# Experts' weights loaded in whole 2 MB buffers instead of halves, for twelve of sixteen pairs

## The chip, the cores and the metric

The kernel runs on one core of a Trainium2 chip. The metric is the device time of one execution, in microseconds; the median of several runs is compared. The core's engines are called PE (TensorE, matmul), PEld (its weight loads), DVE (VectorE), ACT (ScalarE), POOL (GpSimd) and SP (SyncE, which here only issues DMAs). 16 DMA engines move data between HBM and SBUF, the on-chip memory of 128 partitions.

## The reference, cut to what matters

Two transformer blocks run one after the other. The first has two layers of feed-forward, retention and differential attention. The second has a modulated mixer (chunk MLP, attention over latents and context, a gated scan) and then a mixture of experts. The change touches only the experts: 256 tokens, 1024 features, 32 experts in 4 groups, two experts chosen for each token.

```python
def hier_moe(h, w_grp, b_grp, w_exp, b_exp, w1, w3, w2):
    ...
    def expert_block(args):
        xb, e = args
        return (jax.nn.silu(xb @ w1[e]) * (xb @ w3[e])) @ w2[e]

    out = lax.map(expert_block, (buf.reshape(n_blocks, MOE_BLOCK, d), blk_expert)).reshape(-1, d)
    y = jax.ops.segment_sum(out[dest] * gate_sorted[:, None], tok_sorted, num_segments=n_tok)
```

Each expert has three fp32 matrices of 1024 x 512 values, 2 MB each: gate (w1), up (w3) and down (w2). All 32 are computed, for up to 64 tokens each, so 201 MB of weights are read once in this stage.

## The kernel before

The whole program is one stream of weights that SP requests in order, with the other engines behind it. The stage of the experts comes last, from about 1288 us (its first weights) to the end.

**Pairs and units.** The experts are taken two at a time, 16 pairs (PAIRS). A pair has six matrices (BIG_SLOTS = 6): gate of both experts, up of both, down of both, each [128 partitions x 4096 fp32], so 16 KB a partition. Such a matrix is called a unit. They go round a ring of nine buffers (RING_SLOTS = 9): six in `ring`, one in `con`, two in `arena`. Three pairs are a turn (TURN = 3): 18 units, the ring twice. TURNS = 5 turns make 15 pairs; the last pair, 15, stands after the loop.

**Loads.** Each unit is loaded as two halves q = 0, 1 of 1 MB (8 KB a partition), each with its own semaphore in `big_full`. `big` (L589) issues one, `again` (L593) first waits until the matmuls that read the same half of the unit nine places earlier are done (`big_done`). `units` (L598) sets the order: for the two experts' matrices of one part first both halves 0, then both halves 1. As the ring has nine slots and a part two units, the slots of a part's two units are freed by different parts. The first nine units need no such wait; they are issued as the earlier projections free their memory.

**TensorE.** For each pair `pair` (L1275) runs gate_or_up for the gate, 16 scatter matmuls of the pair before, gate_or_up for up, the gather of the next pair's tokens and a few transposes; then `down` (L1299). Each of gate, up and down is 32 matmuls of 128 x 512 for q = 0 and q = 1 together: 16 after the wait for both experts' halves 0 (L1266, L1305), 16 after the wait for halves 1. `pairs` (L1320) has the body of three pairs in a loop of five turns, and pair 15 behind it. What a wait compares with is computed by big_count, in the loop from a register. After pair 15's up part TensorE reads a value that says whether an expert has over 64 tokens and branches (L1341); with these inputs it takes the branch in which only `finish` is left.

**Order.** SP issues in program order, so a wait on SP holds back all later loads. TensorE likewise takes its instructions in order.

Of the kernel before, what the change touches and what calls it, by code (L numbers as in the profile page):

```python
# [98 lines left out]
BIG = 4096  # L99
BIG_SLOTS = 6  # L100
RING_SLOTS = 9
TURN = 3
TURNS = (E // 2 - 1) // TURN
BIG_HALF = BIG // 2
USES = [E // 2 * BIG_SLOTS // RING_SLOTS + (b < E // 2 * BIG_SLOTS % RING_SLOTS) for b in range(RING_SLOTS)]
# [103 lines left out]
def build(nc, stream_ffn, stream_in, stream_out, stream_mod, stream_in2, stream_out2, stream_expert,  # L209
# [4 lines left out]
    with ExitStack() as ctx:  # L214
# [3 lines left out]
        def sem(name):  # L218
            return ctx.enter_context(nc.semaphore(name))
# [12 lines left out]
        def cut(tensor, at, *shape):  # L232

            n = int(np.prod(shape))
            piece = tensor[:, at:at + n]
            if len(shape) == 1:
                return piece
            names = "abcd"[:len(shape)]
            sizes = dict(zip(names[1:], shape[1:]))
            return piece.rearrange(f"p ({' '.join(names)}) -> p {' '.join(names)}", **sizes)  # L240
# [21 lines left out]
        def parts(name, byte, *shape):  # L262
# [141 lines left out]
        big_full = [slot_full[reused[x]] if x in reused else quarter_loaded[quarters[x]] if x in quarters else next(new_full)  # L404
                    for x in range(2 * RING_SLOTS)]
        big_before = [FIRST_FILLS[reused[x]] if x in reused else 16 if x in quarters else 0 for x in range(2 * RING_SLOTS)]
# [29 lines left out]
        pair_turned, hidT_ready, selT_ready, down_ready, ye_ready, big_done, experts_done, out_ready = (  # L436
            sem(x) for x in ("pair_turned", "hidT_ready", "selT_ready", "down_ready", "ye_ready", "big_done", "experts_done", "out_ready"))

        def big_slot(u, b, *shape):

            tensor, at = BIG_AT[(u * BIG_SLOTS + b) % RING_SLOTS]
            return cut(tensor, at, *shape)

        def big_landed(u, b, q):

            return 2 * ((u * BIG_SLOTS + b) % RING_SLOTS) + q

        def big_count(pass_, i, u, b, q):

            at, again = (u * BIG_SLOTS + b) % RING_SLOTS, (u * BIG_SLOTS + b) // RING_SLOTS  # L450
            return pass_ * (16 * USES[at]) + i * 32 + (big_before[2 * at + q] + 16 * again + 16)

        def big_used(unit, q):

            return 4 * (unit // 2) + 2 * q + unit % 2 + 1

        PASS_DONE = PAIRS * BIG_SLOTS * 2
        TURN_DONE = TURN * BIG_SLOTS * 2
# [50 lines left out]
        def _(sp):  # L509
# [83 lines left out]
            def again(pass_, i, unit, q):  # L593
                sp.wait_ge(big_done, pass_ * PASS_DONE + i * TURN_DONE + big_used(unit - RING_SLOTS, q))
                u, b = divmod(unit, BIG_SLOTS)
                big(i * TURN + u, u, b, q)

            def units(first, end):  # L598
                return [(unit, q) for stage in range(first // 2, (end + 1) // 2) for q in range(2) for unit in (2 * stage, 2 * stage + 1)
                        if first <= unit < end]  # L600

            def experts(pass_):
                for unit, q in units(RING_SLOTS, 2 * RING_SLOTS):
                    again(pass_, 0, unit, q)
                with sp.Fori(1, TURNS) as i:
                    for unit, q in units(0, 2 * RING_SLOTS):
                        again(pass_, i, unit, q)
                for unit, q in units(0, BIG_SLOTS):
                    again(pass_, TURNS, unit, q)

# [14 lines left out]
            with sp.If(sp.value_load(most[0:1, 0:1], min_val=0, max_val=SEQ) > CAP):  # L625
                with sp.Fori(1, PASSES) as pass_:
                    sp.wait_ge(big_done, pass_ * PASS_DONE)
                    for unit, q in units(0, RING_SLOTS):
                        u, b = divmod(unit, BIG_SLOTS)
# [9 lines left out]
        def _(pe):  # L639
# [463 lines left out]
            for i in range(2):  # L1103
                for step in range(6):
                    for hh in range(2):
                        rows = slice(64 * hh, 64 * hh + 64)
                        cols = slice((2 * i + hh) * 64, (2 * i + hh) * 64 + 64)
                        to, at = ps[rows, 6 + hh], i * SEQ
# [15 lines left out]
            for i in range(2):  # L1124
                for t in range(2):
                    for hh in range(2):
                        head = 2 * i + hh
                        at = (2 * i + t) * P
# [56 lines left out]
            for i in range(2):  # L1185
                for j in range(4):
                    at = 8 * i + 2 * j
# [70 lines left out]
                pe.matmul(to, ye_hi[:, o * P:o * P + P], selT, start=False, stop=False)  # L1258
                return pe.matmul(to, ye_lo[:, o * P:o * P + P], selT, start=False, stop=last_pair and o % 2 == 1)

            def gate_or_up(pass_, i, u, part):

                pe.wait_ge((hidT_ready, selT_ready)[part], pass_ * PAIRS + i * TURN + u + 1)
                for q in range(2):
                    for e in range(2):
                        pe.wait_ge(big_full[big_landed(u, 2 * part + e, q)], big_count(pass_, i, u, 2 * part + e, q))  # L1266
                    for c in range(4 * q, 4 * q + 4):
                        for e in range(2):
                            rows = slice(CAP * e, CAP * e + CAP)
                            last = pe.matmul(ps[rows, 4 + part, 0:FE], xs[:, c, rows], big_slot(u, 2 * part + e, C, FE)[:, c],  # L1270
                                             start=c == 0, stop=c == C - 1)
                            if c % 4 == 3:
                                last.then_inc(big_done, 1)

            def pair(pass_, i, u, more_pairs=True):  # L1275

                n = pass_ * PAIRS + i * TURN + u
                pe.wait_ge(xs_ready, n + 1)
                pe.wait_ge(xs_rest_ready, n + 1)
                gate_or_up(pass_, i, u, 0)  # L1280
                pe.wait_ge(selT_ready, n + 1)
                pe.wait_ge(ye_ready, 2 * n + 2)
                for o in range(C):
                    scatter(o, False)
                gate_or_up(pass_, i, u, 1)
                if more_pairs:
                    gather(n + 1, 0)
                pe.wait_ge(e_hid_ready, n + 1)
                for f in range(FE // P):
                    last = pe.transpose(ps[:, 4, f * P:f * P + P], e_hid[:, f * P:f * P + P], ident)  # L1290
                last.then_inc(pair_turned, 1)
                if more_pairs:
                    gather(n + 1, 1)
                pe.wait_ge(sel_gate_ready, n + 1)
                for t in range(2):
                    last = pe.transpose(ps[:, 5, t * P:t * P + P], sel_gate[:, t], ident)
                last.then_inc(pair_turned, 1)

            def down(pass_, i, u, more_pairs=True):  # L1299

                n = pass_ * PAIRS + i * TURN + u
                pe.wait_ge(hidT_ready, n + 2)
                for q in range(2):
                    for e in range(2):
                        pe.wait_ge(big_full[big_landed(u, 4 + e, q)], big_count(pass_, i, u, 4 + e, q))  # L1305
                    for half in range(2):
                        if q == 0 and more_pairs:
                            pe.wait_ge((xs_ready, xs_rest_ready)[half], n + 2)
                        for f in (2 * q, 2 * q + 1):
                            for e in range(2):  # L1310
                                rows = slice(CAP * e, CAP * e + CAP)
                                w = big_slot(u, 4 + e, FE // P, D)
                                last = pe.matmul(ps[rows, 6 + half, 0:512], hidT[:, f, rows], w[:, f, half * 512:half * 512 + 512],  # L1313
                                                 start=f == 0, stop=f == FE // P - 1)
                                if half == 1 and f == 2 * q + 1:
                                    last.then_inc(big_done, 1)
                        if q == 1 and half == 0:
                            last.then_inc(down_ready, 1)

            def pairs(pass_):  # L1320
                for half in range(2):
                    gather(pass_ * PAIRS, half)
                with pe.Fori(0, TURNS) as i:
                    for u in range(TURN):
                        pair(pass_, i, u)
                        down(pass_, i, u)
                pair(pass_, TURNS, 0, False)

            def finish(pass_):
                down(pass_, TURNS, 0, False)  # L1330
                pe.wait_ge(selT_ready, (pass_ + 1) * PAIRS + 1)
                for o in range(C):
                    if o % 4 == 0:
                        pe.wait_ge(ye_ready, (pass_ + 1) * PAIRS * 2 + 1 + o // 4)
                    last = scatter(o, True)
                    if o % 2 == 1:
                        last.then_inc(experts_done, 1)
# [2 lines left out]
            pe.wait_ge(most_ready, 1)  # L1340
            with pe.If(pe.value_load(most[0:1, 0:1], min_val=0, max_val=SEQ) > CAP):  # L1341
                with pe.Fori(1, PASSES) as pass_:
                    down(pass_ - 1, TURNS, 0, False)
                    pe.wait_ge(ye_ready, pass_ * (PAIRS * 2) + 2)
                    pairs(pass_)
                finish(PASSES - 1)
# [1353 lines left out]
```

## Time and profile before

| | |
|---|---|
| median of 3 runs | 1801.39 us (1801.21 to 1801.52) |
| profiled execution | 1802.41 us |
| its span, first to last instruction | 1800.50 us |
| granted TensorE clock, mean | 0.993 |
| PE busy in the span | 1752.2 us (97%) |
| DMA moved in the span | 425.81 MB, mean 237 GB/s |

The span is what the profiler recorded of one execution; the profiled execution's time is 1.91 us longer. The profile's slices are 45 us each: a digit is the busy share in tenths, and the rows for DMA and GB/s say how busy the 16 DMA engines were and what they moved.
### The profile page before, as it was taken

The page shows a single profiled execution, that of the slowest core. Times are in us where ns is not written, and L with a number is a line of the kernel's source. Part 1 is how long each engine was busy: PE and PEld are TensorE (multiplying, and loading weights), DVE is VectorE, ACT ScalarE, POOL GpSimd, SP SyncE. Part 2 cuts the span into 40 slices and gives each one's busy share as a digit, 9 for nine tenths or more (in the row PEclk, how much of TensorE's full clock was granted, in tenths as well). Part 3 has the DMA queues.
Part 4 walks back from the last instruction along what each step waited for, and adds up shares of the span by engine and source line. Part 5 has one row for each costly group of instructions (what it writes and reads, how often), then busy time and mean ns, then how long its engine had stood idle before and what let it go on. Part 6 is the DMA issues. An engine that isn't in the chain of part 4 may idle for free.

```text
span 1800.5 us, 30540 instructions
## 1 busy us (share of the span) xinstructions
PE 1752.2 (97%) x12531; PEld 1428.6 (79%) x12532; DVE 895.3 (50%) x1560; ACT 696.2 (39%) x1169; POOL 148.6 (8%) x156
## 2 busy tenths in 40 slices
PE   8999999999999999999999999999889999999997
PEld 8999988899999999998899999577664444445442
DVE  6655666586655765576677665375321111121111
ACT  6444544364445543445455444543421111121110
POOL 1000132210000000022312000001200000000000
PEclk9999999999999999999999999999989999999998
DMA  9555465454554554556545554321379999999996
GB/s 382 197 171 167 161 234 188 164 179 173 172 178 159 181 177 164 176 190 219 211 178 205 175 178 164 85 80 47 152 309 402 422 422 422 422 422 422 422 422 264
DMA packets 89177, 425.81 MB, mean 237 GB/s; under 512 B 17504, under 2 KB 34144, under 8 KB 42976
## 3 DMA queue, kind: packets, MB, share of 16 engines
q1 hardware_dynamic: 88624, 421.01, 62.2%
q10 hardware_dynamic: 432, 3.10, 0.4%
q8 instruction: 87, 1.43, 0.3%
q14 instruction: 34, 0.28, 0.1%
HBM read 423.03 MB, written 1.05 MB: 236 GB/s over the span
## 4 chain that ended last, share of the span: by engine, by line
PE 84%; SPq 5%; DMA 3%; ACT 3%; DVE 3%; issue 1%; DVEq 0%; POOL 0%; POOLq 0%; ACTq 0%
PE ps L657 18%; PE ps L659 17%; PE ps L658 17%; PE ps L1270 9%; SPq L591 5%; PE ps L1313 4%; PE ps L1251 2%; PE ps L982 2%; PE ps L994 2%; PE ps L1227 2%; DMA con<-stream_expert 2%; DMA ring<-stream_expert 2%; PE ps L751 1%; PE ps L988 1%; ACT w_split L1367 1%
## 5 line engine op out<-in xcount | busy, mean ns | idle before, releaser
L1778 DVE TENSOR_TENSOR w_split<-ring,w_split 128x1024 fp32r<-128x1024 f32 x335 | 422.3, 1267 | 353.7 <-ACT w_split L1367 352.8
L657 PE MATMUL ps<-x_hi,w_split 128*128 128x272 f32 (+1 forms) x1856 | 541.8, 292 | 5.3 <-DVE arena L1937 1.8
L659 PE MATMUL ps<-x_hi,w_split 128*128 128x272 f32 (+1 forms) x1856 | 534.6, 288 | 0.0
L658 PE MATMUL ps<-x_lo,w_split 128*128 128x272 f32 (+1 forms) x1856 | 532.5, 287 | 0.0
L1367 ACT ACTIVATE w_split<-ring 128x1024 fp32r<-128x1024 f32 x335 | 350.7, 1054 | 361.6 <-PE ps L659 360.4
L657 PEld LDWEIGHTS ps<-x_hi,w_split 128*128 128x128 f32 x1856 | 350.1, 189 | 18.3 <-issue 9.6
L658 PEld LDWEIGHTS ps<-x_lo,w_split 128*128 128x128 f32 x1856 | 350.2, 189 | 0.3
L659 PEld LDWEIGHTS ps<-x_hi,w_split 128*128 128x128 f32 x1856 | 350.0, 189 | 0.0
L657 PE MATMUL ps<-hid_hi,w_split 128*128 128x272 f32 (+1 forms) x704 | 202.1, 287 | 3.8 <-DVE arena L1879 3.8
L659 PE MATMUL ps<-hid_hi,w_split 128*128 128x272 f32 (+1 forms) x704 | 201.8, 287 | 0.0
L658 PE MATMUL ps<-hid_lo,w_split 128*128 128x272 f32 (+1 forms) x704 | 201.4, 286 | 0.0
L1270 PE MATMUL ps<-ring,arena 128*64 128x512 f32 x704 | 192.3, 595 | 7.6 <-DMA ring<-stream_expert 5.3
L1270 PEld LDWEIGHTS ps<-ring,arena 128*64 128x64 f32 x704 | 59.5, 137 | 103.2 <-issue 97.6
L657 PEld LDWEIGHTS ps<-hid_hi,w_split 128*128 128x128 f32 x704 | 132.7, 188 | 4.6 <-DVE arena L1879 4.6
L658 PEld LDWEIGHTS ps<-hid_lo,w_split 128*128 128x128 f32 x704 | 132.6, 188 | 0.0
L659 PEld LDWEIGHTS ps<-hid_hi,w_split 128*128 128x128 f32 x704 | 132.5, 188 | 0.0
L2458 DVE TENSOR_TENSOR arena<-arena,ps 128x512 f32<-128x512 f32 x16 | 11.0, 688 | 223.1 <-PE ps L1270 223.1
L2513 POOL TENSOR_TENSOR arena<-arena 128x272 f32<-128x272 f32 x30 | 37.0, 1234 | 685.8 <-ACT arena L1387 682.1
L1438 ACT ACTIVATE arena<-arena 128x272 f32<-128x272 f32 (+1 forms) x88 | 37.7, 428 | 141.3 <-DVE arena L1877 141.3
L1721 ACT ACTIVATE arena<-ps,small 128x128 f32<-128x128 f32 x64 | 24.1, 457 | 165.8 <-PE ps L1251 165.8
L1313 PE MATMUL ps<-ring,arena 128*64 128x512 f32 x352 | 80.0, 608 | 4.7 <-issue 4.7
L2469 DVE SCALAR_TENSOR_TENSOR ye_lo<-ps,arena,ye_hi 128x512 fp32r<-128x512 f32 x32 | 24.0, 751 | 97.9 <-ACT ye_hi L1737 82.9
(407 smaller groups left out, 2188.9 us busy)
## 6 DMA issues: line engine op xcount, KB each, us to landing
ring<-stream_expert SPq DMA_DIRECT2D x132, 1024.0 KB, 22.8
ring<-stream_ffn SPq DMA_DIRECT2D x131, 1024.0 KB, 4.8
arena<-stream_expert SPq DMA_DIRECT2D x40, 1024.0 KB, 23.7
ring<-stream_in SPq DMA_DIRECT2D x27, 1024.0 KB, 4.9
ring<-stream_mod SPq DMA_DIRECT2D x24, 1024.0 KB, 7.0
con<-stream_expert SPq DMA_DIRECT2D x20, 1024.0 KB, 23.2
ring<-stream_out SPq DMA_DIRECT2D x12, 1024.0 KB, 4.9
ring<-stream_in SPq DMA_DIRECT2D x42, 256.0 KB, 3.8
```

The lines of the kernel that those rows point to most:

```text
L591: sp.dma_start(big_slot(u, b, BIG)[:, part], stream_expert[pair, b, :, part]).then_inc(big_full[big_landed(u, b, q)], 16)
L657: pe.matmul(to, w[:, 0, k], hi, start=first, stop=False)
L658: pe.matmul(to, w[:, 0, k], lo, start=False, stop=False)
L659: return pe.matmul(to, w[:, 1, k], hi, start=False, stop=last_)
L982: last = pe.matmul(ps[:, b, 0:KEYS], w[:, c], x2n[:, :, c], start=c == 0, stop=c == C - 1)
L994: last = pe.matmul(ps[:, b, at:at + n], x2n[:, t // 2, c, t % 2 * P:t % 2 * P + P], w[:, c], start=c == 0, stop=c == C - 1)
L1270: last = pe.matmul(ps[rows, 4 + part, 0:FE], xs[:, c, rows], big_slot(u, 2 * part + e, C, FE)[:, c], start=c == 0, stop=c == C - 1)
L1313: last = pe.matmul(ps[rows, 6 + half, 0:512], hidT[:, f, rows], w[:, f, half * 512:half * 512 + 512], start=f == 0, stop=f == FE // P - 1)
L1367: nc.scalar.activation(w_split[n % SPLITS][:, 0], half_of(n), ACT.Copy).then_inc(hi_ready, 1)
L1438: nc.scalar.activation(gate_act[:, j % 4, t:T], gate_act[:, j % 4, t:T], ACT.Silu).then_inc(gate_act_ready, 1)
L1778: nc.vector.tensor_tensor(w[:, 1], half_of(n), w[:, 0].bitcast(fp32), ALU.subtract).then_inc(split_ready, 1)
L2513: last = nc.gpsimd.tensor_tensor(sq[:, 0], sq[:, 0], sq[:, c], ALU.add)
```

## The change

For the twelve pairs of turns 1 to 4, SP loads each unit with one DMA of 2 MB, on the semaphore of half 0, once both halves of its slot are free. TensorE waits at q = 0 for both whole units of the part and not at q = 1. The first three pairs (turn 0) and pair 15 keep halves. TensorE's first turn is therefore written out ahead of its loop, with constants in place of registers, and the loop runs over turns 1 to 4. The order of the loads is otherwise kept, unit by unit.

```diff
@@ big_count
-            return pass_ * (16 * USES[at]) + i * 32 + (big_before[2 * at + q] + 16 * again + 16)
+            if q == 0:
+                return pass_ * (16 * USES[at]) + i * 32 + (big_before[2 * at] + 16 * again + 16)
+            return pass_ * (16 * (3 if at < BIG_SLOTS else 2)) + (big_before[2 * at + 1] + 16 * (again if i == 0 else 2) + 16)
...
@@ SP
+            def again_whole(pass_, i, unit):
+                sp.wait_ge(big_done, pass_ * PASS_DONE + i * TURN_DONE + big_used(unit - RING_SLOTS, 1))
+                u, b = divmod(unit, BIG_SLOTS)
+                sp.dma_start(big_slot(u, b, BIG), stream_expert[i * TURN + u, b, :, :]).then_inc(big_full[big_landed(u, b, 0)], 16)
...
                 with sp.Fori(1, TURNS) as i:
-                    for unit, q in units(0, 2 * RING_SLOTS):
-                        again(pass_, i, unit, q)
+                    for unit in range(2 * RING_SLOTS):
+                        again_whole(pass_, i, unit)
...
@@ TensorE, gate_or_up
-            def gate_or_up(pass_, i, u, part):
+            def gate_or_up(pass_, i, u, part, halves):
...
-                        pe.wait_ge(big_full[big_landed(u, 2 * part + e, q)], big_count(pass_, i, u, 2 * part + e, q))
+                        if halves or q == 0:
+                            pe.wait_ge(big_full[big_landed(u, 2 * part + e, q)], big_count(pass_, i, u, 2 * part + e, q))
...
@@ TensorE, down
-                        pe.wait_ge(big_full[big_landed(u, 4 + e, q)], big_count(pass_, i, u, 4 + e, q))
+                        if halves or q == 0:
+                            pe.wait_ge(big_full[big_landed(u, 4 + e, q)], big_count(pass_, i, u, 4 + e, q))
...
@@ TensorE, pairs
-                with pe.Fori(0, TURNS) as i:
+                for u in range(TURN):
+                    pair(pass_, 0, u, True)
+                    down(pass_, 0, u, True)
+                with pe.Fori(1, TURNS) as i:
                     for u in range(TURN):
-                        pair(pass_, i, u)
-                        down(pass_, i, u)
-                pair(pass_, TURNS, 0, False)
+                        pair(pass_, i, u, False)
+                        down(pass_, i, u, False)
+                pair(pass_, TURNS, 0, True, False)
```

## Rows read from the trace of the kernel before

**Rows 1.** The page's 40 slices of the span: weight loads, DMA share, GB/s.
```profile
PEld 8999988899999999998899999577664444445442
...
DMA  9555465454554554556545554321379999999996
GB/s 382 197 171 167 161 234 188 164 179 173 172 178 159 181 177 164 176 190 219 211 178 205 175 178 164 85 80 47 152 309 402 422 422 422 422 422 422 422 422 264
```

**Rows 2.** Windows: stretch, length, busy time of each engine, clock, DMA share, GB/s.
```profile
1340.00:1360.00 20.00, 20.00 (x116) 10.32 (x115) 1.36 (x3) 2.55 (x6) 0.00 (x0) 1.00 0.76 278
...
1380.00:1400.00 20.00, 20.00 (x114) 9.31 (x111) 4.61 (x10) 3.85 (x9) 0.00 (x0) 1.00 1.01 421
```

**Rows 3.** The chain that ended last: start us, us, what; pairs 1 to 3.
```profile
1367.48 6.88 PE ps L1270 x31
...
1394.91 6.87 PE ps L1270 x32
...
1422.36 6.87 PE ps L1270 x32
```

**Rows 4.** Timeline of PE, pairs 14 and 15: start, us, line [idle before <-releaser].
```profile
1733.37 3.65 PE L1270 MATMUL ps<-ring,arena 128*64 128x512 f32 x16 [1.36 <-DMA ring<-stream_expert]
...
1743.31 0.61 PE L1270 MATMUL ps<-ring,arena 128*64 128x512 f32 x1 [0.59 <-DMA con<-stream_expert]
...
1746.90 2.05 PE L1251 MATMUL ps<-arena 128*128 128x128 f32 x16
...
1758.24 3.61 PE L1270 MATMUL ps<-ring,arena 128*64 128x512 f32 x16
1763.17 3.65 PE L1270 MATMUL ps<-ring,arena 128*64 128x512 f32 x16 [1.31 <-DMA ring<-stream_expert]
...
1773.62 3.65 PE L1270 MATMUL ps<-ring,arena 128*64 128x512 f32 x16 [1.12 <-DMA ring<-stream_expert]
...
1783.72 9.12 PE L1313 MATMUL ps<-ring,arena 128*64 128x512 f32 x32 [4.71 <-issue]
```

**Rows 5.** PE's waits on weights in `ring`, 1500 to 1780: total us, times, longest.
```profile
PE ps L1270 <- DMA ring<-stream_expert: 5.9, 6, 1.4
```

**Rows 6.** The constants' table: its issue, its stretch, its queue q10 (31 to 40).
```profile
con<-tables ACTq DMA_DIRECT2D x1, 2512.0 KB, 14.0
...
32.00:39.00 7.00, 7.00 (x57) 7.00 (x57) 5.71 (x11) 4.40 (x7) 0.00 (x0) 1.00 1.01 425
...
DMA packets 305, 3.82 MB, mean 424 GB/s; under 512 B 26, under 2 KB 26, under 8 KB 26
...
q10 hardware_dynamic: 137, 2.57, 67.3%
```

**Rows 7.** DMA queues: 1342 to 1424, 1424 to 1506, whole span.
```profile
q8 instruction: 3, 0.05, 0.2%
...
q1 hardware_dynamic: 4751, 34.60, 101.3%
...
q8 instruction: 87, 1.43, 0.3%
```

**Rows 8.** SP's issues at L591: time, issue to landing (span; 1391 to 1392).
```profile
1384.20 0.35 SPq L591 DMA_DIRECT2D ring<-stream_expert  x1
...
1391.64 0.92 SPq L591 DMA_DIRECT2D ring<-stream_expert  x2
...
1395.07 0.91 SPq L591 DMA_DIRECT2D ring<-stream_expert  x2
...
DMA to landing us min/median/max: 4.8/23.0/30.4
DMA to landing us min/median/max: 8.5/8.5/8.5
```

**Rows 9.** Timeline of PE, pair 0: gate, then up.
```profile
1339.82 7.09 PE L1270 MATMUL ps<-ring,arena 128*64 128x512 f32 x32 [1.71 <-issue]
...
1348.94 7.09 PE L1270 MATMUL ps<-ring,arena 128*64 128x512 f32 x32
```

More of the change, by code:

```diff
@@ L1273, in gate_or_up, with pair @@
                                 last.then_inc(big_done, 1)
-            def pair(pass_, i, u, more_pairs=True):
+            def pair(pass_, i, u, halves, more_pairs=True):
                 n = pass_ * PAIRS + i * TURN + u
@@ L1279, in pair @@
                 pe.wait_ge(xs_rest_ready, n + 1)
-                gate_or_up(pass_, i, u, 0)
+                gate_or_up(pass_, i, u, 0, halves)
                 pe.wait_ge(selT_ready, n + 1)
@@ L1284, in pair @@
                     scatter(o, False)
-                gate_or_up(pass_, i, u, 1)
+                gate_or_up(pass_, i, u, 1, halves)
                 if more_pairs:
@@ L1297, in pair, with down @@
                 last.then_inc(pair_turned, 1)
-            def down(pass_, i, u, more_pairs=True):
+            def down(pass_, i, u, halves, more_pairs=True):
                 n = pass_ * PAIRS + i * TURN + u
@@ L1322, in pairs @@
                     gather(pass_ * PAIRS, half)
-                with pe.Fori(0, TURNS) as i:
+                for u in range(TURN):
+                    pair(pass_, 0, u, True)
+                    down(pass_, 0, u, True)
+                with pe.Fori(1, TURNS) as i:
                     for u in range(TURN):
-                        pair(pass_, i, u)
-                        down(pass_, i, u)
-                pair(pass_, TURNS, 0, False)
+                        pair(pass_, i, u, False)
+                        down(pass_, i, u, False)
+                pair(pass_, TURNS, 0, True, False)
             def finish(pass_):
-                down(pass_, TURNS, 0, False)
+                down(pass_, TURNS, 0, True, False)
                 pe.wait_ge(selT_ready, (pass_ + 1) * PAIRS + 1)
@@ L1342, in _ @@
                 with pe.Fori(1, PASSES) as pass_:
-                    down(pass_ - 1, TURNS, 0, False)
+                    down(pass_ - 1, TURNS, 0, True, False)
                     pe.wait_ge(ye_ready, pass_ * (PAIRS * 2) + 2)
```

## The prediction, made before the changed kernel was run

> **What bounds the kernel now.** I read the page's slices first [rows 1]. TensorE is busy for 97% of the span by the page's table, but from slice 31 on (about 1350 us) the DMA row stands at 9 and 422 GB/s, and the weight loads fall from 9 to 4 tenths. That is the stage the change touches: the sixteen pairs of experts. Next the same stage by windows, to see where the transfers are not at their limit [rows 2]: from 1340 to 1360 they move 278 GB/s, from 1380 on 421 GB/s at a share of 1.01, and the slices keep 422 to the last [rows 1]. So the DMA engines stop once, because the nine slots are full and TensorE has not yet begun, and never again.
>
> Then who sets the pace. The chain of waits gives TensorE's own rhythm while data is there: a gate part starts at 1367.48, 1394.91 and 1422.36, so 27.45 us a pair [rows 3]. The timeline of the end shows the second half of pair 14's gate matrices starting at 1733.37 and that of pair 15 at 1763.17 [rows 4]: 29.80 us a pair, which is 12.58 MB at 422 GB/s. TensorE is thus 2.35 us a pair faster than the transfers; it lives on the lead it has after the first pairs and catches up near the end. Its waits on weights in the ring's main buffer are only six, 5.9 us in all, none over 1.4 us [rows 5]. The tail after the last weights is not touched: a pause of 4.71 us at the branch, then 9.12 us of matmuls at a falling clock [rows 4].
>
> Hence the end of the kernel is: the moment the DMA stream saturates, plus the bytes at the stream's rate, plus what TensorE does after the data it needed last. The change can act on the rate, on TensorE's tail behind the data, on a dry queue, and on what else the DMA engines must carry.
>
> **The change, part by part.**
>
> *The rate of the stream.* 144 transfers of 1 MB (8 KB a partition) become 72 of 2 MB (16 KB a partition). No row shows a 16 KB row of data. The nearest is the table of constants, 2512 KB, so 19.6 KB a partition [rows 6]. While it came, 2.57 MB took 67.3% of 16 engines over 9 us, 37.7 engine-us per MB; the 1 MB transfers take 101.3% of 16 engines over 82 us for 34.60 MB, 38.4 engine-us per MB [rows 6, 7]. That is 1.9% less. By the wall, the stretch with the table moved 425 GB/s against 422 without it [rows 1, 6]; with 2.57 of 3.82 MB in long rows, 0.7% becomes 1.05% for the long rows alone. If the cost is one per row, a row of 16 KB keeps 84% of what one of 19.6 KB saves (1/8 - 1/16 against 1/8 - 1/19.6). So: 0.9% by the wall, 1.6% by the engines' time, and nothing if the cost goes by bytes. Twelve pairs are 12 x 29.80 = 358 us of stream, which gives 3.2, 5.7 or 0 us. I take the wall's, 3.2 us, as busy shares above 1.00 show that packets overlap and their time overstates. All but 6 of the 144 halves replaced arrive before the data that counts (pair 14's up matrices, below), so 3.1 us of it reach the end. SP's issues run ahead of a queue that a transfer needs 23.0 us (median) to pass [rows 8]; fewer issues gain nothing.
>
> The fixed cost of a transfer is a different matter. The shortest time from issue to landing is 4.8 us, yet 1 MB lands every 2.48 us (29.80 / 12) [rows 4, 8]: the rest overlaps with the transfers queued ahead. The Trainium skill ("DMA: Bandwidth & Descriptors", Bandwidth) gives 341 GB/s for 1 MB against 425 for 16 MB and advises batching; its fit of about 2.0 us a transfer would make 72 fewer transfers worth 144 us. The trace has 422 GB/s at 1 MB already, so it does not agree for a full queue.
>
> *TensorE's tail.* Pairs 3 to 14 now wait for both halves at once. In the long stretch that costs nothing: 2.35 us a pair of slack in TensorE take it up, since the matmuls are the same and only start later. What counts is the last whole pair. Its gate would start at 1733.37 with all 32 matmuls; its up part cannot start before its last half has landed, at 1743.31 where now only 16 matmuls remain [rows 4]. From there TensorE runs without a gap: 7.02 us of up (7.09 less the overlap with the next group), then 11.34 us (1746.90 to 1758.24) to the gate of pair 15, which starts at 1761.67; 9.12 us more to its up part (1339.82 to 1348.94 in pair 0 [rows 9]), at 1770.79, and 7.09 us of matmuls, done at 1777.88. Its halves have landed by then (second half of up at about 1773.5, needed at 1774.3). Today that part ends at 1773.62 + 3.65 = 1777.27. So +0.6 us, at an unchanged rate.
>
> *The unrolled first turn.* The register arithmetic of three pairs goes away. It lies beside running matmuls, no gap between TensorE's groups is seen there [rows 9]: 0, at most 0.2 us before the first matmul. But TensorE's program now has the body twice. During the first turn (1342 to 1424) there were 3 instruction packets of 16 KB, during the second (1424 to 1506) none, as the loop's code was already there [rows 7]. Now the second turn fetches again: 3 or 4 more, in a stretch where the DMA engines have no time to spare. One takes 0.3% x 1800.5 x 16 / 87 = 1.0 us of one engine. A transfer has landed only when its slowest engine is done, so the cost is the largest pile on one engine: 0 if they fall on engines that were ahead, 4 us if all four fall on the one that is latest. I take 0.5 us, near the lower end: with three or four packets and sixteen engines a pile of one is the likeliest, and it counts in full only on the engine that is latest. The Trainium skill ("Runtime: NRT & Kernel Launch", Instruction fetch mechanics) says that the sequencer fetches in 16 KiB blocks by its own DMA queue, ahead of need; size and queue agree with the rows. The loop's return stays as cheap as now, as the body is the same length.
>
> *The wait of the whole slots.* A whole waits for the second half of its slot. For a slot released by the down part that is 3.43 us later (issues at 1391.64 and 1395.07) [rows 8]. Behind it on SP stand all later weights, and TensorE needs them. The half issued at 1391.64 landed 8.5 us later, against 4.8 us with an empty queue: 3.7 us of work were queued ahead of it. The first whole (its slot was last read by pair 1's up part, which ends at 1367.48 + 9.12 + 7.09 = 1383.7, so it is free in both halves at SP's issue at 1384.20 [rows 3, 8, 9]) puts 2.49 us more in front, so 3.7 + 2.49 - 3.43 = 2.8 us stay. That is the thinnest place; issue to landing grows from there to its median of 23.0 us. Cost 0; each us that it goes dry would end the kernel 1 us later. The same dry stretch at the start (1342 to 1375) is in halves in both kernels.
>
> **Sum.** -3.1 + 0.6 + 0.5 = -2.0 us. The profiled execution had 1802.41 us (span 1800.50, 1.91 around it), so 1800.4; it stands 1.02 us above the median of 1801.39, so the forecast is 1799.4 us, 0.11% less. Within 0.2% (3.6 us) is about what a measurement of this kernel can't tell from no change.
>
> **Rivals.**
> - Cost by bytes: the long rows save nothing. Then +0.6 + 0.5, 1802.5 us. For it: 425 against 422 GB/s is a small difference over 7 us. Chance 0.28, also within 0.2%.
> - The engines' time is right: 1.6%, -5.5 + 0.6 + 0.5 = -4.4 us, 1797.0 us. Chance 0.17. The floor is TensorE: with weights never late its 27.45 us a pair put pair 15's gate at 1339.82 + 15 x 27.45 = 1751.6 against 1758.24, so more than some 10 us can't be gained.
> - Fixed cost per transfer on the path: 72 x (4.8 - 2.48) = 167 us by rows, of which that floor leaves 10: 1791 us. The full rate at 1 MB speaks against it. 0.01.
> - Slower: the new instruction packets pile up on the latest DMA engine. Four of 1.0 us, +0.6 for the tail and no gain from long rows: 1806.0 us. It decides from three packets on one engine. Against it: sixteen engines to fall on. 0.07.
> - The queue runs dry at the first wholes: if a 2 MB transfer starts later than the 2.8 us allow, some 2.5 us, with the tail and no rate gain 1805.0 us. 0.05.
> - A clock spell: waiting for wholes gathers TensorE's two short waits into one at the gate. The 1.71 us wait before pair 0 brought no fall, the 4.71 us one did, and cost 9.12 - 7.09 = 2.0 us [rows 4, 9]. Expected waits are some 1.4 us. With the two costs above and no gain 1804.5 us; 0.03.
>
> **Chances.** The forecast itself, a rate gain of 0.4 to 1.3%, 0.39; with "cost by bytes" 0.67 within 0.2%, and I leave 0.67 to it. Faster 0.18 (0.17 + 0.01), slower 0.15 (0.07 + 0.05 + 0.03). The range goes from the engines' time with a little more, 1796.0, to 1805.0, where the dry queue ends; about 0.15 lie outside.
>
> **What would show it.** Right: one issue of 2048 KB instead of two; in the stretch 1450 to 1650, 424 to 427 GB/s at the same share; pair 15's gate running on from pair 14's down part without the pause of 1.31 us in its middle, and the branch's pause after it unchanged; 3 or 4 instruction packets of 16 KB more between 1424 and 1506. Wrong: 422 GB/s as before (then 1802.5); a window between 1380 and 1430 under 415 GB/s (the dry queue); TensorE's waits on weights over 2 us, or a granted clock under 1.00 between 1400 and 1780.

## The result: 0.3% faster, just past the low end of the range

| | before | changed |
|---|---|---|
| median | 1801.4 us (1801.21 to 1804.36) | 1795.78 us (1794.07 to 1797.77) |
| profiled execution | 1802.41 us | 1795.78 us |
| its span | 1800.50 us | 1794.0 us |
| granted TensorE clock, mean | 0.993 | 0.994 |

Seven runs of each on one chip give the ratio 0.9967, with a 95% interval from 0.9957 to 0.9978: 5.6 us less, and no change at all (1.0) lies outside the interval. The forecast was 1799.4 us and "within 0.2%" the likeliest case; the range began at 1796.0. Executions in a slow state are left out of every ratio below: one of the changed kernel in a later series, which took 2256.09 us at a granted clock of 0.72, and two of the four of experiment 3.

The slices of the changed kernel, to be laid beside [rows 1]: weight loads, DMA share, GB/s.

```profile
PEld 8999988899999999998899999578665445444443
...
DMA  9544465445444554456545554231279999999996
GB/s 380 201 172 166 163 235 189 165 169 184 164 172 160 186 179 173 165 188 230 192 174 213 188 178 175 78 87 48 110 320 392 428 427 427 430 428 429 427 427 273
```

From slice 32 on there is 427 to 430 GB/s where 422 stood. Nothing ahead of the experts has changed. The windows, with the columns of [rows 2], say where the rise begins:

```profile
1340.00:1360.00 20.00, 20.00 (x118) 10.75 (x114) 1.30 (x4) 2.60 (x6) 0.00 (x0) 1.00 0.78 285
1380.00:1400.00 20.00, 20.00 (x114) 9.31 (x112) 4.61 (x10) 3.85 (x9) 0.00 (x0) 1.00 1.02 426
1400.00:1420.00 20.00, 20.00 (x118) 10.63 (x116) 2.26 (x6) 3.07 (x8) 0.00 (x0) 1.00 1.01 428
1450.00:1650.00 200.00, 200.00 (x1094) 94.47 (x1091) 33.85 (x73) 34.41 (x74) 0.00 (x0) 1.00 1.01 428
```

It begins with the first whole units, at 1380 to 1400, and stays. The DMA engines are no less busy (1.01); in that time they carry more. The same 200 us of the kernel before:

```profile
1450.00:1650.00 200.00, 200.00 (x1093) 94.22 (x1090) 33.85 (x73) 34.81 (x74) 0.00 (x0) 1.00 1.01 422
```

Then the end, the timeline of TensorE, to be laid beside [rows 4]. Pair 0's gate [rows 9] comes first.

```profile
1339.45 7.09 PE L1278 MATMUL ps<-ring,arena 128*64 128x512 f32 x32 [1.51 <-issue]
...
1728.13 7.09 PE L1278 MATMUL ps<-ring,arena 128*64 128x512 f32 x32 [0.96 <-DMA ring<-stream_expert]
...
1738.03 0.61 PE L1278 MATMUL ps<-ring,arena 128*64 128x512 f32 x1 [0.72 <-DMA con<-stream_expert]
...
1745.06 2.05 PE L1258 MATMUL ps<-arena 128*128 128x128 f32 x16
...
1756.41 7.04 PE L1278 MATMUL ps<-ring,arena 128*64 128x512 f32 x32
...
1765.47 7.09 PE L1278 MATMUL ps<-ring,arena 128*64 128x512 f32 x32
...
1777.95 8.55 PE L1322 MATMUL ps<-ring,arena 128*64 128x512 f32 x32 [3.63 <-issue]
```

Each group is now 32 matmuls behind one wait. Three moments split the gain of the profiled pair. From pair 0's gate to pair 14's last awaited weights (1743.31 before, 1738.03 now) it took 403.49 us and takes 398.58: -4.91, the stream. From there to the end of pair 15's up part it took 33.96 us (to 1777.27) and takes 34.53 (to 1765.47 + 7.09 = 1772.56): +0.57, the tail. Pair 0 began 0.37 earlier; nothing ahead of it was changed, and over twelve profiles (all but that of experiment 3) this moment lies anywhere between 1338.27 and 1340.16. These three make -4.71. After them come the pause at the branch, 4.71 before and 3.63 now, the matmuls behind it, 9.12 and 8.55, and 0.1 us in smaller gaps: -1.8 more, to 6.5 us of span. Whether that last part belongs to the change, the experiments had to say. The 4.91 us of the stream do come again: the same stretch takes 398.40 us in the changed kernel run once more (experiment 7) and 398.31 with the branch exchanged (experiment 6), against 403.41 to 403.71 in the three other kernels that load all in halves with rows of 8 KB.

### The profile page after: what moved, and what is told of

Same layout as the page of the kernel before. It is cut to its first block, busy times and chain, and to the rows that moved or that the text cites. A ratio compares the mean times of both kernels' runs of the same rounds, so it can differ in the third digit from the quotient of the medians.

```text
span 1794.0 us, 30211 instructions
## 1 busy us (share of the span) xinstructions
PE 1750.6 (98%) x12532; PEld 1429.3 (80%) x12532; DVE 895.5 (50%) x1560; ACT 696.2 (39%) x1169; POOL 147.7 (8%) x156
## 4 chain that ended last, share of the span: by engine, by line
PE 88%; DMA 4%; ACT 3%; DVE 3%; issue 1%; DVEq 0%; POOL 0%; POOLq 0%; SPq 0%; ACTq 0%
PE ps L664 18%; PE ps L666 17%; PE ps L665 17%; PE ps L1278 11%; PE ps L1322 6%; PE ps L1258 3%; PE ps L989 2%; DMA con<-stream_expert 2%; DMA arena<-stream_expert 2%; PE ps L1001 2%; PE ps L1234 2%; PE ps L758 1%; PE ps L995 1%; ACT w_split L1379 1%; DVE w_split L1790 1%
## 5 line engine op out<-in xcount | busy, mean ns | idle before, releaser
L1258 PEld LDWEIGHTS ps<-arena 128*128 128x128 f32 x512 | 62.3, 199 | 12.7 <-issue 12.2
```

Of the source, the lines that this page charges most:

```text
L1258: last = pe.matmul(ps[:, 6 + half, (c % 4) * P:(c % 4) * P + P], h2t[:, t, c * P:c * P + P], sel[:, t], start=t == 0, stop=t == 1)
```

## The experiments

The first theory, from the profile after: the DMA engines pay something for every row of data (one partition's contiguous piece), and rows of 16 KB halve their number. The rivals were that fewer transfers (72 instead of 144), the new pattern of waits, the unrolled body, or the different pause at the branch made the gain. The lines of code below are cut: each `...` stands for arguments or lines left out.

**1. Fewer transfers with rows as short as before.** The weights are laid out in HBM as two contiguous blocks of 8 KB rows for each matrix; a whole is still one DMA of 2 MB, with twice the rows.

```diff
-    sp.dma_start(big_slot(u, b, BIG), stream_expert[i * TURN + u, b, :, :]).then_inc(...)
+    sp.dma_start(big_slot(u, b, 2, BIG_HALF), stream_expert[i * TURN + u, b].rearrange("h p n -> p h n")).then_inc(...)
...
```

> The changed kernel, but each weight matrix stands in HBM as two blocks [2][128][2048], so that a 2 MB transfer is made of 256 rows of 8 KB instead of 128 rows of 16 KB. Same number of transfers, same waits. Theory R (each row costs a DMA engine about 9 ns beside its bytes, and that is what the change saves): 2 MB land every 4.96 us as before the change, not every 4.89; the loss of the fixed cost of 72 completions is 0.01 us each; time 1801 to 1802.5 us. Theory C (fewer transfers are what counts): 4.89 us a matrix and 1795.8 us.

Measured: 1801.1 us against 1800.86 for the kernel before on the same chip, ratio 1.0001 [0.9991, 1.0010]. Its window, its queue q1 in that window (packets, MB, share of 16 engines), and pair 0's gate, pair 14's last awaited weights and pair 15's up part:

```profile
1450.00:1650.00 200.00, 198.26 (x1080) 93.21 (x1078) 33.87 (x73) 34.34 (x73) 0.00 (x0) 1.00 1.01 422
...
q1 hardware_dynamic: 10928, 84.28, 101.2%
...
1340.16 7.09 PE L1278 MATMUL ps<-ring,arena 128*64 128x512 f32 x32 [1.51 <-issue]
...
1743.53 0.61 PE L1278 MATMUL ps<-ring,arena 128*64 128x512 f32 x1 [0.85 <-DMA con<-stream_expert]
...
1770.99 7.09 PE L1278 MATMUL ps<-ring,arena 128*64 128x512 f32 x32
```

The whole gain is gone and the rate is 422 GB/s again, with half the transfers. So the number of transfers, the waits and the unrolled body give nothing. This kernel also shows the tail by itself: from 1340.16 to 1743.53 are 403.37 us, as before the change, and from there to 1770.99 + 7.09 are 34.55, against 33.96 before, +0.6.

**2. Shorter rows still, and the layout alone.** Both change the kernel before. In the first each half comes in rows of 4 KB; in the second it is one contiguous 1 MB block of HBM, in rows of 8 KB as before.

```diff
 # rows of 4 KB
-    sp.dma_start(big_slot(u, b, BIG)[:, part], stream_expert[pair, b, :, part]).then_inc(...)
+    sp.dma_start(big_slot(u, b, 2, 2, BIG_HALF // 2)[:, q], stream_expert[pair, b, 2 * q:2 * q + 2].rearrange("h p n -> p h n")).then_inc(...)
...
 # layout alone
-    sp.dma_start(big_slot(u, b, BIG)[:, part], stream_expert[pair, b, :, part]).then_inc(...)
+    sp.dma_start(big_slot(u, b, BIG)[:, part], stream_expert[pair, b, q, :, :]).then_inc(...)
...
```

> The kernel before, all in 1 MB transfers, but of 256 rows of 4 KB instead of 128 rows of 8 KB. Theory R: 8 more rows an engine at 9 ns are 0.07 us a MB, so 2.56 us a MB instead of 2.487, about 414 rows-bound GB/s 410 instead of 422; over the 166 transfers after the stream saturates +11.8 us: 1813 us. Theory C: number of transfers unchanged, 1801.4 us.

> Control for the first: the kernel before with the weights in HBM as [2][128][2048], so that each 1 MB half is one contiguous block of HBM, rows still 8 KB. Theory R: 422 GB/s, 1801.4 us within 1 us. A rival that the gain comes from reading HBM in one contiguous piece instead of every other 8 KB: part or all of the gain shows here, 1796 to 1799 us and 425 to 428 GB/s.

Measured: 1813.63 us, ratio 1.0072 [1.0055, 1.0089], for rows of 4 KB, where a cost of 9 ns a row had been worked out beforehand as 1813; 1800.53 us, 0.9999 [0.9989, 1.0009], for the layout alone. The window of the first and its queue q1:

```profile
1450.00:1650.00 200.00, 195.65 (x1062) 91.50 (x1058) 33.51 (x73) 33.66 (x72) 0.00 (x0) 1.00 1.03 410
...
q1 hardware_dynamic: 21248, 81.92, 102.6%
```

Three sizes, one law. By the stream's rate 1 MB (1048576 bytes) takes 2.56 us in rows of 4 KB (410 GB/s), 2.485 in rows of 8 KB (422) and 2.45 in rows of 16 KB (428). An engine has a sixteenth of the rows: 16, 8 and 4 for each 1 MB. Eight rows more cost 0.075 us and four fewer save 0.035, so some 9 ns for each row on each engine, at all three lengths (the rates are rounded to 1 GB/s, which leaves the second step between 7 and 10 ns; q1's bytes in the 200 us, 84.37 and 85.63 MB, make it 9.1). Whether a half is one contiguous block of HBM or every other 8 KB doesn't matter.

**3. The same rows in other transfers.** To vary the number of transfers at rows of 16 KB, each whole was split into two DMAs of 64 partitions.

```diff
-    sp.dma_start(big_slot(u, b, BIG), stream_expert[i * TURN + u, b, :, :]).then_inc(...)
+    for part in (slice(0, P // 2), slice(P // 2, P)):
+        sp.dma_start(big_slot(u, b, BIG)[part], stream_expert[i * TURN + u, b, part, :]).then_inc(...)
...
```

> The changed kernel, but each 2 MB matrix comes as two transfers of 1 MB, one for partitions 0 to 63, one for 64 to 127: rows stay 16 KB, the number of transfers is that of before. Theory R: 4.90 us for the two, 427 to 428 GB/s, 1796 to 1797 us. Theory C: 4.97 us and 1801 to 1802 us. If 64 partitions do not use all 16 engines evenly, far slower, up to half the rate: then it tells nothing on rows.

Measured: 2105.41 us in the median of four (2048.46 to 2142.34), ratio 1.1455 [1.136, 1.155]. Both theories missed it; the half rate had been named as a third case, for engines that are used unevenly. The window is that of the profiled execution, which took 2142.34 us:

```profile
1450.00:1650.00 200.00, 112.66 (x493) 47.74 (x493) 17.74 (x39) 16.93 (x37) 0.00 (x0) 0.79 1.01 217
```

The mean share of the 16 engines is 1.01, so hardly any stands idle, yet they move 217 GB/s, half the rate, and TensorE's granted clock falls to 0.79 as it waits. The run says nothing on rows or transfers; it shows another limit, which the last section names.

**4. The unrolled turn alone.** The kernel before, with the first turn written out on TensorE and all loads in halves.

```diff
-                with pe.Fori(0, TURNS) as i:
+                for u in range(TURN):
+                    pair(pass_, 0, u)
+                    down(pass_, 0, u)
+                with pe.Fori(1, TURNS) as i:
```

> The kernel before with the first turn of TensorE's loop written out and nothing else: all loads stay halves. It prices the second copy of the loop's body: 3 to 4 more instruction packets of 16 KB while the stream is full. The prediction's term says +0.5 us (1.0 us on one engine, in full only on the latest): 1801.5 us against 1801.0. The pile-up rival says +4 us. If the unrolled code itself were the source of part of the gain, below 1800.

Measured: 1801.05 us against 1801.2, ratio 0.9997 [0.9988, 1.0006]. Its DMA queues from 1424 to 1506, the second turn:

```profile
q1 hardware_dynamic: 4731, 34.46, 101.0%
q8 instruction: 4, 0.07, 0.3%
```

The four new instruction packets are there, where [rows 7] had none in that stretch. Their cost is too small for the time; from pair 0's gate to pair 14's last awaited weights this kernel takes 403.71 us, 0.2 to 0.3 more than the three without the copy, while experiment 1, which has the copy too, takes 403.37.

**5. Half the dose, and the full one.** In one kernel only turns 3 and 4 use wholes, with the first three turns in one loop. In the other every unit of the loop is a whole, those of the first three pairs too, and TensorE has a single copy of the body.

```diff
 # half the dose (TensorE; SP alike)
+                with pe.Fori(0, 3) as i:
+                    for u in range(TURN):
+                        pair(pass_, i, u, True)
+                        down(pass_, i, u, True)
-                with pe.Fori(1, TURNS) as i:
+                with pe.Fori(3, TURNS) as i:
 # full dose (SP; on TensorE one loop over all turns)
-                for unit, q in units(RING_SLOTS, 2 * RING_SLOTS):
-                    again(pass_, 0, unit, q)
+                for unit in range(RING_SLOTS, 2 * RING_SLOTS):
+                    again_whole(pass_, 0, unit)
```

> Whole transfers for the six pairs of turns 3 and 4 only; turns 0 to 2 in halves in one loop, turns 3 and 4 in another. Theory R says that each of the 36 wholes saves 0.078 us wherever it stands in the full stream: 2.8 us, less 0.6 us for the tail and 0.3 for the second body: 1799.1 us. A rival that the gain comes from the branch or the tail, which are the same here as in the changed kernel: 1795.8 us.

> Whole transfers for all fifteen pairs of the loop, with the loop over five turns as before and no second copy of the body; only pair 15 in halves. Worked out from the issue times: the first reload starts 3.4 us later than with halves, but the stream is full again from the sixth reload on, and then stands 0.4 us behind the changed kernel; without the second body some 0.3 us less. 1796 us, like the changed kernel. If the wait for the first whole slots costs in full: 1799.2 us.

Measured: half the dose 1798.08 us, ratio 0.9982 [0.9972, 0.9991], -3.1 us; the full dose 1796.92 us, 0.9978 [0.9968, 0.9987], -4.3 us; both against 1801.2. In the kernel with half the dose the rate changes inside one execution:

```profile
1450.00:1550.00 100.00, 100.00 (x553) 47.94 (x550) 15.44 (x34) 16.34 (x36) 0.00 (x0) 1.00 1.01 422
...
1600.00:1700.00 100.00, 96.12 (x528) 46.36 (x524) 16.81 (x37) 18.28 (x40) 0.00 (x0) 1.00 1.01 428
```

422 GB/s among the halves and 428 among the wholes of one execution rule out the chip, the layout and a difference from run to run. Half the dose was expected at 1799.1 us, from -2.8 for the stream and +0.6 for the tail. Its profile has -2.4 (401.13 us from pair 0's gate to pair 14's last awaited weights) and +0.6, so the 1 us more that was gained isn't in the stream; its pause at the branch is 3.58 us in place of 4.71, and the interval, -1.6 to -5.0, holds both figures.

The full dose gains no more than the change, and was expected at 1796. Its stream runs at 428 GB/s, but the same stretch takes 400.53 us where the change has 398.58, as it starts later. The first 10 us from pair 0's gate, in this kernel and in the changed one:

```profile
1338.27:1348.27 10.00, 10.00 (x52) 4.58 (x54) 0.85 (x2) 0.60 (x1) 0.00 (x0) 1.00 0.21 58
```

```profile
1339.45:1349.45 10.00, 10.00 (x52) 4.92 (x54) 0.85 (x2) 0.60 (x1) 0.00 (x0) 1.00 0.50 157
```

58 GB/s against 157 are 1.0 MB less in 10 us, 2.3 us of stream, of which a part is made good in the next 30. Wholes wait for both halves of a slot just where the slots are what the stream lacks. The intervals of this kernel and the change overlap, so the times alone don't rank them.

**6. The branch.** The pause behind pair 15's up part was 4.71 us in the profile before and 3.63 after. The two arms of the branch are exchanged, so that the one taken stands directly behind it.

```diff
-            with pe.If(pe.value_load(most[0:1, 0:1], min_val=0, max_val=SEQ) > CAP):
+            with pe.If(pe.value_load(most[0:1, 0:1], min_val=0, max_val=SEQ) < CAP + 1):
+                finish(0)
+            with pe.Else():
                 with pe.Fori(1, PASSES) as pass_:
...
-            with pe.Else():
-                finish(0)
```

This was done to the changed kernel, to the kernel before, and to the one with the full dose, in that order:

> The changed kernel with the two arms of TensorE's last branch exchanged, so that the arm that runs stands right behind and no code has to be fetched from afar. The pause behind the branch was 4.71 us before and 3.63 us after the change. If it is the fetch: the pause goes, down's first half starts when hidT is ready (about 1774.8 in the changed kernel's trace, now 1777.95), its second half when the last weights have landed (1777.5), at full clock: 4 to 4.5 us less, 1791.5 us. If the pause is a wait for the last weights under another name: no change, 1795.8 us.

> The kernel before the change, with the two arms of TensorE's last branch exchanged and nothing else. If the 4.71 us pause there is the fetch of the distant arm: down's first half starts at about 1779.5 (hidT ready, its weights landed at 1778.5), its second half when the last weights land, at 1783.4, so it ends near 1787.1 instead of 1792.84: 5.7 us less, 1795.5 us. If the exchange and the long rows are independent, the difference to the changed kernel with the same exchange (1791.3) is what the long rows are worth without the branch's part, 4.2 us. If the pause only hid a wait for weights: 1801 us.

> All fifteen pairs of the loop in whole transfers, one copy of the body, and the branch's arms exchanged. The two alone gave 1796.9 and 1791.3 (this one on the changed kernel): 1792.4 us if they add up; below 1791 if the second copy of the body costs more than its packets.

Measured: the changed kernel 1791.33 us against 1801.2, ratio 0.9942 [0.9929, 0.9956]; the kernel before 1796.73 against 1800.77, 0.9977 [0.9968, 0.9986]; the full dose 1793.38 against 1800.77, 0.9955 [0.9943, 0.9968]. The first is the fastest kernel of the study. Its timeline, where pair 15's down part stood behind 3.63 us of pause and took 8.55:

```profile
1764.15 7.09 PE L1278 MATMUL ps<-ring,arena 128*64 128x512 f32 x32
...
1772.12 0.66 PE L1298 MATMUL ps<-con,arena 128*128 128x128 f32 x4 [0.89 <-DVE arena L2470]
...
1773.46 7.09 PE L1322 MATMUL ps<-ring,arena 128*64 128x512 f32 x32 [0.47 <-ACT arena L1742]
```

The pause is 0.47 us, a wait for the data itself, and the 32 matmuls take 7.09 us at the full clock. That they took 8.55 us behind the pause was the clock. The windows of these 32 matmuls, in the changed kernel and with the branch exchanged (the clock is the third figure from the end):

```profile
1777.95:1786.50 8.55, 8.55 (x32) 2.85 (x33) 0.75 (x1) 0.69 (x1) 0.00 (x0) 0.82 0.01 2
```

```profile
1773.46:1780.55 7.09, 7.08 (x32) 2.23 (x33) 1.04 (x2) 1.00 (x3) 0.00 (x0) 1.00 0.17 68
```

8.55 us at 0.82 are 7.0 us at 1.00, and so are the 9.12 us of the kernel before, at 0.77. In the kernel before the same edit leaves a short wait for weights in the middle of the down part:

```profile
1779.38 3.65 PE L1313 MATMUL ps<-ring,arena 128*64 128x512 f32 x16 [0.47 <-ACT arena L1730]
1783.42 3.65 PE L1313 MATMUL ps<-ring,arena 128*64 128x512 f32 x16 [0.38 <-DMA ring<-stream_expert]
```

Against their own kernels before, these two stand at -4.0 and -9.9 us, 5.8 apart; with the pause in both the change is worth 5.6. So the gain doesn't need the pause. The wait of 0.38 us shows that in the kernel before the last weights come too late for the second half of the down part. In the changed one they come in time for it: they too are still on their way when the down part begins, with 0.46 MB to come, but the last of them are in before 1776, and the second 16 matmuls follow without a wait.

**7. The changed kernel once more,** unedited, on the chip of those two runs.

> The changed kernel once more, on the chip of the two others, for a second profile: 1795.8 us; the stream at 428 GB/s again; the pause at the branch anywhere between 3.4 and 4.8 us, since it has been 3.6 to 5.4 us in seven kernels. If the shorter pause (3.63 against 4.71 us) belongs to the change, it is 3.6 us again.

Measured: 1795.78 us against 1800.77, ratio 0.9974 [0.9964, 0.9984], -5.0 us. TensorE's wait at the branch in this execution:

```profile
PE ps L1322 <- issue: 3.9, 1, 3.9
```

The same kernel had 3.63 us in its first profile. The other kernels with long rows up to pair 14 have 3.6 (half the dose) and 3.8 (full dose); those without have 4.1 (experiment 1), 4.2 (the layout alone), 4.3 (the unrolled turn), 4.7 (before) and 5.4 (rows of 4 KB). None of the first group is above any of the second. The windows of just this pause, for the kernel before, for rows of 4 KB, for the changed kernel and for the full dose (the last two columns are DMA share and GB/s):

```profile
1779.01:1783.72 4.71, 0.00 (x1) 0.03 (x1) 0.29 (x1) 0.78 (x3) 0.00 (x0) 0.71 0.48 198
```

```profile
1789.61:1794.96 5.35, 0.00 (x0) 0.03 (x1) 0.29 (x1) 0.78 (x3) 0.00 (x0) 0.76 0.58 227
```

```profile
1774.32:1777.95 3.63, 0.00 (x1) 0.03 (x1) 0.29 (x1) 0.78 (x3) 0.00 (x0) 0.94 0.38 156
```

```profile
1775.09:1778.87 3.78, 0.00 (x0) 0.03 (x1) 0.29 (x1) 0.78 (x3) 0.00 (x0) 0.88 0.15 61
```

In the first three the pause is longer the more of the weights' stream still runs beside it. The full dose does not fit: its share is 0.15, far the lowest, and its pause of 3.78 us is no shorter than the changed kernel's 3.63. So what sets the pause's length stays open. It is 3.7 us in the mean of the four with long rows against 4.3 in the four with rows of 8 KB, some 0.6 us. That is one execution of each, and it was not tried by itself. The matmuls behind the pause took from 8.4 to 10.0 us, with the granted clock and not with the kind of row: the longest, 9.99 us, is the full dose's, at a clock of 0.71.

## Why the prediction was wrong

**The step that failed is the rate of the stream.** The prediction had two readings of the same rows, 0.9% by the wall and 1.6% by the engines' time, and took the wall's. The rate rose by 1.5%: 85.66 MB in the 200 us from 1450, where it had been 84.37. The queue q1 of the changed kernel, 1424 to 1506, beside that of [rows 7]:

```profile
q1 hardware_dynamic: 2398, 34.95, 100.3%
q8 instruction: 4, 0.07, 0.3%
q14 instruction: 1, 0.01, 0.0%
```

That makes 82 x 16 x 1.003 / 34.95 = 37.65 engine-us per MB against 38.4, 2.0% less, where 1.6% had been worked out for rows of 16 KB. The term was put at -3.1 us; on TensorE it measured -4.91. The cost of 9 ns a row gives 72 x 8 x 9 ns = 5.2 us, as each engine has 8 rows fewer in each whole, and 5.0 us for the 69 wholes that arrive before the data that counts. With -4.9 in place of -3.1 the sum is -3.8 instead of -2.0, and 1797.6 us. So what occurred lies between the forecast and the rival "the engines' time" (-5.5 us of stream, 1797.0 us, chance 0.17), nearer to the rival.

Why the wall's reading was too low: it came from one window of 7 us, in which a third of the bytes were in short rows. It rested on a difference of 3 GB/s between figures rounded to 1, and that was scaled twice, up for the share of long rows and down for their length. But the engines' time is not the true reading either. The forecast had held against it that busy shares above 1.00 come from overlap and overstate, and they do: in the stretch above it says 2.0%, over the 200 us from 1450 (q1 at 101.4% for 84.37 MB, then 100.6% for 85.63) 2.2%, and for rows of 4 KB 4.2% more, where the wall has 1.5% less and 3.0% more. That the 1.6% read off the table came so near to 1.5% is in part luck. The term took one of two readings where the truth lay between them.

**TensorE's tail** was right: +0.6 said, +0.57 in the profiled pair and +0.6 in experiment 1. Pair 15's gate does run on from pair 14's down part with no pause in its middle.

**The second copy of the body** was right in the count (four packets of 16 KB, and one smaller), and 0.5 us was more than the traces show: experiment 4 measures -0.15 us in the medians, with an interval from -2.2 to +1.1 us, which a cost of 0.5 fits and a pile of 4 us does not. By the stretch up to pair 14's weights the copy costs at most 0.3 us.

**The dry queue** didn't come. The stretch from 1380 to 1400 has 426 GB/s, and the whole that SP issued at 1394.69, near where [rows 8] had two halves at 1395.07, took to landing:

```profile
DMA to landing us min/median/max: 10.3/10.3/10.3
```

A half with an empty queue took 4.8 us [rows 8], and the second half's bytes are 2.45 us more, so some 3 us of work were still ahead of it, close to the 2.8 us that the working had left.

**The fixed cost of a transfer** is hidden by the queue, as was said: 72 fewer transfers are worth nothing in experiment 1. The Trainium skill ("DMA: Bandwidth & Descriptors", Anatomy of one DMA — SWDGE (gpsimd) path) fits 2.0 us a transfer, for transfers issued by GpSimd; 72 times that, an estimate of 144 us, doesn't show here. **A clock spell** didn't come: the granted clock is 1.00 throughout the long stretch. TensorE's waits there:

```profile
PE ps L1278 <- DMA ring<-stream_expert: 2.6, 4, 1.0
PE ps L1278 <- DMA arena<-stream_expert: 1.2, 1, 1.2
...
PE ps L1278 <- DMA con<-stream_expert: 0.7, 1, 0.7
```

None is over 1.2 us, so the slack of TensorE took up the waits for whole units, as the working said.

**The pause at the branch** was expected to stay as it was. It varies from 3.6 to 5.4 us over the kernels, and may give some 0.6 us of the gain, which is not shown. This is the term that the sum lacked, next to the mis-sized one: -4.9 for the stream, +0.6 for the tail and -0.6 for the pause make -4.9, against medians of -5.6 and, once more, -5.0.

What stays open: what makes up the 0.7 us between that sum and -5.6, which lies within the interval of the ratio (-4.0 to -7.7) and is less than the 1.9 us over which pair 0's begin varies. What sets the length of the pause, and whether the change shortens it. And how much of the 2 us by which the full dose is behind the change, with the branch exchanged in both, comes from the later start: up to pair 14's last awaited weights it is 0.8 us behind there (399.12 against 398.31) and 2.0 us without the exchange, and the start was not tried alone.

## What to carry to other kernels

In a full DMA stream count the rows, not the transfers: 9 ns per row and engine are 1.5% of the stream's rate between rows of 8 and 16 KB and 3% between 4 and 8 KB, while half the number of transfers gave nothing. Keep small pieces where buffers are short and the queue is not full yet. To price a row size that a trace shows only briefly, take the GB/s of the short window and the engine time per MB of its own queue as two bounds: here the window said 0.9%, the engine time 1.6% and, in the full stream, 2.0 to 2.2%, and 1.5% came. A row size that decides a forecast is worth a run of its own. Put the arm that a branch nearly always takes directly behind it: one exchange was worth 4 us here, beside 5.6 for the whole change, and the profile had shown it as a wait on "issue".

## What the runs showed of the hardware

**A taken branch to distant code is a code fetch.** The 3.6 to 5.4 us at the branch go when the taken arm follows in order. One instruction packet of 16 KB arrives during the pause, here in the changed kernel from 1774.32 to 1777.95:

```profile
q8 instruction: 1, 0.02, 1.6%
```

With the branch exchanged there is none from 1770 to 1773.46, where the matmuls begin; it arrives beside them. The pause has a price behind it too: the granted clock is 0.82 in the 32 matmuls that follow, which take 8.55 us, and 1.00 without the pause, where they take 7.09. The Trainium skill ("Runtime: NRT & Kernel Launch", Instruction fetch mechanics) says that a taken branch to code outside what was fetched makes the engine wait for a new fetch; the timeline of experiment 6 agrees, 3.63 us against 0.47.

**Transfers of 64 partitions ran at half the rate.** 217 GB/s at a mean busy share of 1.01 (experiment 3), where the same 16 KB rows in transfers of 128 partitions gave 428. Why is not settled: these runs show it for two DMAs on one queue only, and no other split was tried.
